# Ordering the first loads of a fused decoder layer by waits between them

## The edit

In the first tile the transfers are no longer all issued at once. On SyncE's queue, row blocks 4 to 7 of x wait until block 3 has landed; the rotary angles wait for chunk 1, the second and third constant rows for chunk 2. On GpSimd's queue, chunk 0 waits for row block 0, chunk 1 for row block 7, chunks 2 and 3 for chunk 1; the pooling weights are issued after chunk 3.

```diff
@@ sync_program
             for tb in range(NTB):
+                if tb == 4:
+                    sp.wait_ge(l_x0[3], 16)
                 sp.dma_start(out=xr[tb], in_=x_block(0, tb)).then_inc(l_x0[tb], 16)
             load_row(0)
+            sp.wait_ge(l_ring[1], 16)
             load_angles(0)
+            sp.wait_ge(l_ring[2], 16)
             load_row(1)
             load_row(2)
@@ gpsimd_program
-            load(0, 0, 1, 2)
+            pool.wait_ge(l_x0[0], 16)
+            load(0, 0)
+            pool.wait_ge(l_x0[7], 16)
+            load(0, 1)
+            pool.wait_ge(l_ring[1], 16)
+            load(0, 2, 3)
             pool.dma_start(out=pwb[:].rearrange("p g d -> p (g d)"), in_=pw_d).then_inc(l_pw, 16)
-            load(0, 3, 4)
+            load(0, 4)
             pool.wait_ge(l_cf, 16)
```

## The program it belongs to

```python
h = rmsnorm(x, ln_mix)
z = h @ w_in                      # q|k|v|g|pool channels|branch gates, 1024 -> 5632
qh = rotary(q) * RET_QK_DIM ** -0.5;  kh = rotary(k)
ret = retention_chunkwise(qh, kh, vh)           # 4 heads, chunks of 128 rows
y_ret = (silu(g) * groupnorm(ret) * gn_gain) @ w_ret_up
y_pool = multiscale_pool(pu, pool_w, pool_scale) @ w_pool_up
mixed = sigmoid(gA) * y_ret + sigmoid(gB) * y_pool
x = x + mixed @ w_o
x = x + square(relu(rmsnorm(x, ln_mlp) @ w_up)) @ w_down
out = rmsnorm(x, ln_final)
```

## The kernel as it stood

| | |
|---|---|
| time, median of 3 | 1982.99 us (1981.07 to 1983.38) |
| profiled execution | 1982.36 us, its span 1980.7 us |
| spans of the 8 cores | 1976.8 to 1980.7 us |
| TensorE matmul busy | 1901.6 us (96%) |
| VectorE, ScalarE, GpSimd busy | 966.2, 716.9, 539.3 us |
| chain that ended last | PE 87%, DVE 6%, issue 2%, DMA 2% |
| DMA share, 10 to 15 us and 45 to 50 us | 1.03 and 0.91 |
| DMA share, 60 to 70 us | 0.28 |

### Profiler output for the unedited kernel

One profiled execution on the slowest core, in us unless ns is written; L12 is line 12 of the kernel. 1 busy time (PEld: TensorE's weight loads), 2 busy tenths in 40 slices (PEclk: granted clock), 3 DMA queues, 4 the chain that ended last, 5 costly groups with the idle time before them and its releaser, 6 DMA issues.

```text
span 1980.7 us, 29298 instructions; the slowest of 8 cores (1976.8 to 1980.7 us)
## 1 busy us (share of the span) xinstructions
PE 1901.6 (96%) x9760; PEld 908.6 (46%) x9760; DVE 966.2 (49%) x1908; ACT 716.9 (36%) x1277; POOL 539.3 (27%) x613
## 2 busy tenths in 40 slices
PE   2999899999999999999999999999999998999998
PEld 1444444444445444444444544444444454444443
DVE  2457653343635756234464675523465466543225
ACT  1455514123345543312244652422224466141112
POOL 0135432112023732311103453122101444421220
PEclk9999999999999999999999999999999999999999
DMA  9445455355646236445383334643456242453432
GB/s 196 91 74 80 93 136 99 53 109 94 137 77 108 53 96 148 76 86 121 59 183 64 75 65 122 134 85 70 104 107 146 44 86 57 117 106 64 86 64 85
DMA packets 41583, 190.64 MB, mean 96 GB/s; under 512 B 12000, under 2 KB 12256, under 8 KB 25056
## 3 DMA queue, kind: packets, MB, share of 16 engines
q0 software_dynamic: 18576, 134.36, 39.3%
q1 hardware_dynamic: 22864, 54.43, 8.1%
HBM read 306.34 MB, written 16.78 MB: 163 GB/s over the span
## 4 chain that ended last, share of the span: by engine, by line
PE 87%; DVE 6%; issue 2%; DMA 2%; ACT 1%; DVEq 0%; SPq 0%; ACTq 0%
PE ps L348 83%; DMA gx<-x 2%; PE ps L354 2%; DVE stat L749 1%; DVE stat L761 1%; DVE stat L759 1%; DVE stat L760 1%; PE ps L423 1%; ACT ps L578 1%; PE ps L410 1%; PE ps L411 1%; DVE St L786 0%; DVE stat L756 0%; DVE stat L757 0%; PE ps L398 0%
## 5 line engine op out<-in xcount | busy, mean ns | idle before, releaser
L348 PE MATMUL ps<-ring,hT 128*128 128x512 bf16 x2048 | 461.0, 382 | 0.0
L348 PE MATMUL ps<-ring,mem 128*128 128x512 bf16 x2048 | 447.4, 379 | 0.0
L348 PE MATMUL ps<-sgh,ring 128*128 128x512 bf16 x2048 | 445.3, 379 | 0.0
L716 DVE TENSOR_TENSOR gx<-ps,gx 128x512 f32<-128x512 f32 x320 | 220.2, 690 | 219.4 <-PE ps L348 219.2
L652 ACT ACTIVATE scr<-ps 128x512 f32<-128x512 f32 x256 | 152.8, 597 | 461.5 <-PE ps L348 461.5
L348 PEld LDWEIGHTS ps<-sgh,ring 128*128 128x128 bf16 x2048 | 199.8, 98 | 238.1
L348 PE MATMUL ps<-hT,ring 128*128 128x512 bf16 x1280 | 308.4, 385 | 0.0
L348 PEld LDWEIGHTS ps<-ring,mem 128*128 128x128 bf16 x2048 | 199.5, 98 | 236.7
L348 PEld LDWEIGHTS ps<-ring,hT 128*128 128x128 bf16 x2048 | 198.4, 98 | 225.3 <-issue 4.4
L923 POOL DMA_DIRECT2D ring<-wall x128 | 71.1, 556 | 824.7 <-PE ps L348 788.3
L852 DVE TENSOR_TENSOR mem<-scr 128x512 bf16<-128x512 f32 x128 | 88.6, 692 | 350.5 <-ACT scr L652 350.5
(11 more groups left out here) (82 smaller groups left out, 1626.4 us busy)
## 6 DMA issues: line engine op xcount, KB each, us to landing
ring<-wall POOLq DMA_DIRECT2D x128, 1024.0 KB, 10.3
gx<-x SPq DMA_DIRECT2D x40, 512.0 KB, 7.3
out<-gx SPq DMA_DIRECT2D x32, 512.0 KB, 3.2
vzx<-x SPq DMA_DIRECT2D x24, 512.0 KB, 5.2
rows<-rows SPq DMA_DIRECT2D x3, 512.0 KB, 8.8
cst<-cosT SPq DMA_DIRECT2D x4, 256.0 KB, 5.1
cst<-sinT SPq DMA_DIRECT2D x4, 256.0 KB, 7.3
cbs<-cb SPq DMA_DIRECT2D x1, 288.0 KB, 4.1
```

The source lines that it names most:

```text
L348: ins = pe.matmul(out, lhsT=lhsT, rhs=rhs, start=i == 0, stop=i == len(pairs) - 1)
L716: dve.tensor_tensor(out=x_, in0=bank(*name)[:], in1=x_, op=ALU.add).then_inc(free(*name)[0], 1)
```

## A guess before measuring

TensorE was taken to bound most of the span and the DMA engines the first 60 us. Query products some 22 us earlier, 20 us of it reaching the end, gave 1963 us, between 1956 and 1973.

## Timing with the edit

Run time stayed within half a per cent, down by 0.33%.

| | before | after |
|---|---|---|
| time, median of 7 | 1983.35 us | 1976.64 us |
| ratio, 95% interval | | 0.9967 (0.9954 to 0.9979) |
| profiled execution | 1982.36 us, span 1980.7 | 1977.56 us, span 1975.7 |
| spans of the 8 cores | 1976.8 to 1980.7 us | 1965.8 to 1975.7 us |
| TensorE matmul busy | 1901.6 us | 1900.8 us |

The kernel is 6.7 us faster, a third of one per cent. The forecast was 1963 us, with 1973 us as its upper end. In some executions the cores of one die are granted a lower clock; those that are over 1.5% longer for it are left out of the ratios, and where a profiled execution has such cores, cores of the other die are read.

The account below looks back on a forecast made before the run.

Parts of the forecast that it names:

- The early start: First tile on TensorE: products start at about 20 us, query products at about 57 us, some 22 us earlier.
- its last step: First tile: products of the first two chunks end near 56 us, about when chunk 3 lands; query products follow.
- The step that failed: From the query products on, TensorE runs without gaps; 20 us of some 22 us reach the end.
- the wrong rival: Gated chunks take 16 us or more each, chunk 3 lands after 85 us, end about 1989 us; slower 0.04.

## Review

### Why the prediction was wrong

**The main cause of the measured outcome.** The change brought TensorE's work forward as forecast and took most of that back through a wait that the forecast did not look at: the first rotary rotation of q (on VectorE and GpSimd, before TensorE can go on with it) needs the sine table, which the change sends behind weight chunk 1, beside chunks 2 to 6. The table landed at 78.7 us, 41.1 us after its issue, and TensorE stood for 14.9 us. With the tables alone issued early again and every other wait of the change kept, the kernel took 1959.3 us in place of 1976.6 us.

**The early start: right, its last step partly by luck.** The forecast was a first product at about 20 us and the query products (the first that need chunks 2 and 3) at about 57 us. In the trace they start at 21.3 and 57.8 us, from 38.2 and 79.4 us. The landings were estimated in the right order and each 1 to 6 us too early: row block 0 at 8 us (forecast 7; 16.6 us before the change), chunk 1 at 37.1 (34), chunk 2 at 50.7 (45), chunk 3 at 57.6 us (53 to 55). The forecast had TensorE busy with chunks 0 and 1 until 56 us; it was through at 52.8 us and waited 5.0 us for chunk 3. Two errors of some 3 us, in opposite directions, left the start where it was forecast.

**The step that failed:** that from the query products on TensorE would run without gaps, so that 20 of the 22 us won would reach the end. The forecast let the angles travel beside chunks 2 and 3 and gave them no deadline. Their deadline is the end of the first query product, since its rotation reads them: before, the first rotation began at 81.3 us and the table had landed at 55.2 us, so there were 26 us of room. The change moved the deadline forward by some 20 us (to about 61 us) and the table back by 23.5 us (78.7 against 55.2 us), so the rotation began 17 us late. TensorE covered a part of that with three more products and stood for 14.9 us. Both times were in the trace of the kernel before: the sine table issued at 18 us with 37.1 us to landing, and the first rotation at 81.3 us, waiting for TensorE alone.

**The size of what was lost.** The idle time of 14.9 us is not all of it. TensorE's granted clock fell during the stall: it was 0.50, the lower of its two levels (1.2 GHz), by 82 to 86 us and 0.99 by 86 to 88 us, and the 16 matmuls after the stall took 5.46 us where the next 16 took 3.62 us, all at 2.4 GHz. The Trainium skill, page TensorE: Matmul & The Clock Gate, section Part 1: The HAM clock gate, states that the clock is throttled by default and that activity releases it; the trace agrees, since the rate was low right after the idle stretch and full again later. The same happened after the 5.0 us in which TensorE waited for chunk 3: the 32 matmuls behind that wait took 9.18 us, where 32 took 7.07 us on a core that had waited 1.1 us. The account closes when like cores are compared. With the tables alone issued early, the slowest of cores 0 to 3 (core 3, span 1956.8 us) started the second product of a block of rotated q with its constant diagonal matrix (the second diagonal product) at 68.4 us, the slowest core of the changed kernel (1975.7 us) at 87.6 us. Of these 19.2 us, 14.9 are the stall and 2.0 the clock after it; 2.3 come from a shorter wait for chunk 3 (3.4 against 5.0 us) and the clock behind that. The spans differ by 18.9 us, the median times by 17.3 us; the time itself varies by 1 to 2 us between executions.

**Why the table was late.** Not by its own size: issued at 17.1 us it landed in 11.6 us. Not by its late issue alone: issued at 36.6 us with chunk 4 and the following ones held behind it, it took 21.5 us, and the kernel took 1960.7 us. And not a fixed time after issue: sent 10.8 us later still, it landed at 76.7 us, and the kernel took 1976.2 us, the same. It lands about when the chunks issued beside it are through: in the changed kernel chunk 6 at 78.6 us and the table at 78.7 us. The Trainium skill, page DMA: Bandwidth & Descriptors, section Queues, rings and completion order, says that each DMA engine takes turns between the queues that have work, a packet at a time. The trace agrees in so far as the table, on another queue than the chunks, took longer the longer chunks stood beside it (21.5 against 41.1 us); no run here shows the turns themselves, and turns alone don't explain why the cosine table, of the same size and issued 0.4 us ahead on the same queue, landed after 7.3 us.

**The forecast had the wrong rival.** Its way to a slower kernel was that each gated chunk pays issue and landing in turn, 16 us or more, so that chunk 3 lands after 85 us. Chunks 0 and 1 took 12.6 and 10.1 us and chunk 3 landed at 57.6 us; the wait for it cost 5.0 us and about 2 us through the clock. With the early tables the time would have been near the forecast, 1959.3 us against 1963 us.

**Where the rest of the gain comes from.** On the slowest core the second diagonal product is 2.3 us earlier than before the change, yet the span is 5.0 us shorter. The other 2.7 us come later, in the second tile. There TensorE waits twice for VectorE's state `St`; before the change, on core 7:

```profile
679.81 0.38 PE L423 MATMUL ps<-vzx,mem 128*128 128x256 bf16 x2 [1.30 <-DVE St L786]
694.64 0.38 PE L423 MATMUL ps<-vzx,mem 128*128 128x256 bf16 x2 [2.10 <-DVE St L786]
```

and after it, on core 2:

```profile
677.25 0.38 PE L427 MATMUL ps<-vzx,mem 128*128 128x256 bf16 x2 [0.93 <-DVE St L790]
691.39 0.38 PE L427 MATMUL ps<-vzx,mem 128*128 128x256 bf16 x2 [1.42 <-DVE St L790]
```

The two waits are 1.05 us shorter, and so they are on all eight cores (1.30 and 2.1 us on each before, 0.93 and 1.4 us on each after). The rows of 680 to 700 us (stretch, busy time of PE, PEld, DVE, ACT, POOL, then granted clock, DMA share, GB/s), first of the kernel before, then of the changed one, show that the clock fell there only before the change:

```profile
680.00:700.00 20.00, 17.89 (x97) 8.77 (x96) 14.05 (x31) 12.35 (x20) 15.29 (x15) 0.91 0.10 19
680.00:700.00 20.00, 18.58 (x115) 9.91 (x113) 13.67 (x41) 12.36 (x20) 13.24 (x14) 1.00 0.21 37
```

A fall like this costs 1.7 us. The slowest core had four of them before the change, one in each tile behind a wait for `St`, and three after it. 2.3 + 1.05 + 1.7 us is the 5.0 us.

**What stays open.** The forecast did not count these 2.7 us, so that part of the gain is luck; the runs do not show why the two waits became shorter. What decides whether such a fall comes was not tested either: in the first tile of the changed kernel every core waits 2.1 us for `St`, and the clock falls on cores 0, 2, 4, 5 and 7 and not on 1, 3 and 6. And what lets one table through and holds up the next is not shown.

### What to carry to other kernels

When a change brings the critical engine's work forward, every input of that work gets an earlier deadline, small tables included: list each transfer with its landing and its first reader, and move none of them back without that comparison. When large loads share the DMA engines, let the large ones wait and the small and early-needed ones go ungated; here holding back the weight chunks gave the gain (24 us), and a wait ahead of 512 KB of tables took 17 us of it. In a busy stretch a transfer's time to landing can measure the backlog around it and not its size: the same 256 KB table took 11.6, 21.5 and 41.1 us.

### What the runs showed of the hardware

- The cosine and the sine table have the same size and are issued 0.4 us apart on one queue. In the changed kernel, with two chunks issued right behind them, the cosine landed after 7.3 us and the sine after 41.1 us (with chunk 4 held back, 7.2 and 21.5 us). Issued at 48 us in the middle of a backlog, both took 28 us. What lets the first one through is not shown.
- The cores' spread grew: the spans of the 8 cores were 3.9 us apart before and 9.9 us apart after. On the three cores with the shortest spans (1965.8 to 1967.0 us) the second diagonal product started at 82.6 to 84.0 us, on the four longest (1974.8 to 1975.7 us) at 86.5 to 87.6 us. That is half of the distance; the other half are three falls of the granted clock, in the first, third and fourth tile, of 1.7 us each, which the three short cores did not have. From the second diagonal product to the end these took 1883.0 to 1883.2 us, the other five 1888.1 to 1888.3 us.
- A stall of 14.9 us cost about 2 us more through the clock after it, and so did one of 5.0 us. Waits of 2.1 us for VectorE were followed by a lower clock on some cores and not on others.
